# Layer 0 of a float32 decoder on one core: head pairs in five visits to TensorE, stick-breaking operands turned by DMA, sums in split form, and an opening in two tiles

## The edit

- The eight soft pairs of layer 0 are visited two at a time, in five visits (after halves 4, 12, 20, 28 and 36) in place of eleven; the even pairs use banks 0 and 1, the odd ones 2 and 3.
- The stick-breaking queries and keys are split into 16-bit words by VectorE, transposed by a DMA and merged (and the queries scaled) by ScalarE; the four `qkT` of TensorE for them go.
- The product with `tri` becomes two products with fp32r operands: ScalarE copies `t_buf` to `t_hi`, VectorE makes `t_lo`, both in a new step "rest" two halves after the scores. The product with `ones` stays float32.
- The two stick-breaking masks are applied to the two diagonal blocks of columns alone, and in place; the exponential reads the scores from PSUM.
- At the opening the first two tiles of xT are made first (`first_tiles`), then the first split, then the other two tiles; the second chunk comes in halves with semaphores of their own, and x's second part is loaded ahead of the first chunk's second half. TensorE multiplies zeros 11 times at the beginning where it did 15 times, and 18 times later where it did 12 times.

```diff
...
-GROUPS_A = ((4, 7, 11, 14, 17, 21, 24, 27, 31, 34, 37), (0, 1, 2, 3, 4, 5, 6, 7), 3, 7)
-FIRST_B = ((39, 42, 45, 48, 51, 54), FOUR, 2, 0)
-SLOTS24 = ((1, 5, 9, 13, 17, 21), FOUR, 2, 6)
-TURN_A = (7, 9, 11, 12, 14, 16, 17, 19)
+VISITS_A = (4, 12, 20, 28, 36)
+FIRST_B = ((39, 42, 45, 48, 51, 54), FOUR, 2)
+SLOTS24 = ((1, 5, 9, 13, 17, 21), FOUR, 2)
+TURN_A = (7, 8, 11, 12, 15, 16, 19, 20)
...
+def visit_steps(pv, qk):
+    gone, scored = min(pv, default=0), max(pv + qk) + 1
+    return ([("pv", j, gone, scored) for j in pv] + [("qk", j, gone, scored) for j in qk]
+            + [(what, j, gone, scored) for j in pv for what in ("hi", "lo")])
+def chain_steps(j, t, at, merge):
+    return [(what, j, 0, 0) for what, k in (("score", at), ("scale", at + 1), ("words", at + 2),
+                                            ("merge low", merge), ("merge high", merge + 1)) if k == t]
+def steps_a(t):
+    out = []
+    for i, v in enumerate(VISITS_A):
+        if v == t:
+            out += visit_steps([2 * i - 2, 2 * i - 1] if i else [], [2 * i, 2 * i + 1] if i < 4 else [])
+    for j in range(8):
+        v = VISITS_A[j // 2]
+        out += chain_steps(j, t, v + 2 * (j % 2), v + 4 + 2 * (j % 2))
+    return out
...
-    keep = np.concatenate([k > q, np.ones((P, P)), k > q], 1)
+    keep = k > q
     parts = {
         "b_keep": keep,
-        "b_mask": np.where(keep > 0, 0.0, NEG),
+        "b_mask": np.where(keep, 0.0, NEG),
...
-        def score_banks(j, kind):
-            b0 = 0 if kind == "soft" else 2 * (j % 2)
+        def score_banks(j):
+            b0 = 2 * (j % 2)
             return work_all[:, b0:b0 + 2, 0:S384]
-        def out_banks(j, kind):
-            b0 = 2 if kind == "soft" else 2 * (j % 2)
+        def out_banks(j):
+            b0 = 2 * (j % 2)
             return work_all[:, b0:b0 + 2, S384:NB]
-        def both(t):
-            return t.unsqueeze(1).broadcast_to([P, 2, S384])
+        def cut(t):
+            return t.rearrange("p h (b k) -> p h b k", k=P)[:, :, 0:3:2, :]
+        def for_cut(t):
+            return t[:, :].unsqueeze(1).unsqueeze(1).broadcast_to([P, 2, 2, P])
...
+        TURNS_B = ((19, (29, 31), 33, q_nat, qT, NA // 2), (33, (36, 37), None, k_nat, kT, NA // 2),
+                   (41, (49, 50), 51, q_nat, qT, NA // 2 + PAIRS), (51, (54, 55), None, k_nat, kT, NA // 2 + PAIRS))
...
+            def needed(x0, k):
+                return (first_lo, 1) if x0 + k == 0 else (xT_ready, x0 + k // 2 + 1)
...
-                        if k == 0 and kind == "stick":
-                            qkT(q_nat, qT, PLAIN_Q)
-                            qkT(k_nat, kT, PLAIN_K)
...
             e.begin()
+            e.first_tiles()
+            e.first_split(0)
             xT(0, 0)
-            e.first_split(0)
             e.first_split(1)
-            e.keep_busy(12)
+            e.keep_busy(18)
...
+                for words, merges, scale, src, dst, scored in TURNS_B:
+                    if t in merges:
+                        e.nat_merge(dst, merges.index(t), scored - n.pair.c)
+                    if t == scale:
+                        e.nat_scale(HD ** -0.5)
+                    if t == words:
+                        nat_words(src, True)
                 if t == 38:
-                    qkT(q_nat, qT, PLAIN_Q)
-                    qkT(k_nat, kT, PLAIN_K)
...
+            def in_halves(k, loaded, after_first=None):
+                for h in range(2):
+                    sp.dma_start(raw[:, k, h * HALF:(h + 1) * HALF].rearrange("p (t n) -> p t n", t=2),
+                                 first[2 * k + h][:, :, 0:NB]).then_inc(loaded if h == 0 else raw_loaded[k], 16)
+                    if h == 0 and after_first:
+                        after_first()
+                n.chunk.c += 1
+            in_halves(0, first_loaded, lambda: load_x(sp, 1))
...
-                columns(even_w_in[0], slice(first, first + NB), after=after({t: turn_weights for t in TURN_A}, [(k, 4 * i + k) for k in range(4)]))
-            out_projection(even_w_out[0])
+                columns(even_w_in[0], slice(first, first + NB), after=after({**{t: turn_weights for t in TURN_A}, **{t: turn_nat for t in (14, 21, 25)}},
+                              [(k, 4 * i + k) for k in range(4)]))
+            out_projection(even_w_out[0], {1: turn_nat})
...
+            def first_tiles():
+                act.wait_ge(xT_done, 1)
+                for kt in range(2):
+                    last = act.activation(xT_hi[:, kt, :], xT_banks(0, None)[0][:, kt * SEQ:(kt + 1) * SEQ],
+                                          ACT.Copy, scale=gains[:, kt:kt + 1])
+                last.then_inc(first_hi, 1)
...
+                if (what, kind) == ("rest", "stick"):
+                    if pair == NA // 2 + 1:
+                        act.wait_ge(big_loaded, 16 * len(BIG))
+                        act.activation(tri_r[:, :], c["tri"][:, :], ACT.Copy).then_inc(tri_made, 1)
+                    act.wait_ge(mid_ready, pair)
+                    act.activation(t_hi[:, :, :], t_buf[:, :, :], ACT.Copy).then_inc(thi_ready, 1)
                 if (what, kind) == ("mid", "stick"):
                     act.wait_ge(s_ready, pair)
-                    act.activation(p_buf[:, :, :], p_buf[:, :, :], ACT.Exp).then_inc(pt_ready, 1)
+                    act.activation(p_buf[:, :, :], score_banks(j), ACT.Exp).then_inc(pt_ready, 1)
...
+            def first_tiles():
+                dve.wait_ge(first_hi, 1)
+                for kt in range(2):
+                    last = dve.scalar_tensor_tensor(
+                        out=xT_lo[:, kt, :], in0=xT_banks(0, None)[0][:, kt * SEQ:(kt + 1) * SEQ],
+                        scalar=gains[:, kt:kt + 1], in1=xT_hi[:, kt, :].bitcast(F32), op0=ALU.mult, op1=ALU.subtract)
+                last.then_inc(first_lo, 1)
...
-                    dve.tensor_tensor(p_buf[:, :, :], score_banks(j, kind), both(c["b_mask"][:, :]),
+                    dve.tensor_tensor(cut(score_banks(j)), cut(score_banks(j)), for_cut(c["b_mask"]),
                                       ALU.add).then_inc(s_ready, 1)
...
-                    dve.tensor_tensor(t_buf[:, :, :], t_buf[:, :, :], both(c["b_keep"][:, :]),
+                    dve.tensor_tensor(cut(t_buf[:, :, :]), cut(t_buf[:, :, :]), for_cut(c["b_keep"]),
                                       ALU.mult).then_inc(mid_ready, 1)
+                if (what, kind) == ("rest", "stick"):
+                    dve.wait_ge(thi_ready, pair - NA // 2)
+                    dve.tensor_tensor(t_lo[:, :, :], t_buf[:, :, :], t_hi[:, :, :].bitcast(F32), ALU.subtract).then_inc(tlo_ready, 1)
...
-                keep_busy(15)
+                keep_busy(11)
...
-                    pe.wait_ge(mid_ready, pair)
+                    pe.wait_ge(tri_made, 1)
+                    pe.wait_ge(tlo_ready, pair - NA // 2)
                     pe.wait_ge(oT_ready, n.pair.value(gone))
-                    banks = score_banks(j, kind)
+                    banks = score_banks(j)
+                    for part in (t_hi, t_lo):
+                        for b in range(2):
+                            pe.matmul(banks[:, b, :], tri_r[:, :], part[:, b, :], start=False, stop=False,
+                                      skip_group_check=True)
                     for b in range(2):
-                        pe.matmul(banks[:, b, :], c["tri"][:, :], t_buf[:, b, :], start=False, stop=False,
-                                  skip_group_check=True)
                         last = pe.matmul(banks[:, b, P:SEQ], c["ones"][:, :], t_buf[:, b, SEQ:S384], start=False,
                                          stop=True, skip_group_check=True)
...
```

More of the change, by code:

```diff
@@ L33 @@
 NEG = -1e30
-PLAIN_Q, PLAIN_K = -1, -2
 S384 = 3 * P
@@ L101, in loop, with steps_at @@
                 v.i, v.c, v.per = None, c + rounds * k, 0
-def steps_at(slots, k, kind):
-    at, pairs, lag, merge = slots
+def steps_at(slots, k):
+    at, pairs, lag = slots
     visit, later = [], []
@@ L112, in steps_at @@
         if t == k:
[L113 to L116, removed]
+            visit = [("mid", mid, gone), ("pv", pv, gone), ("qk", qk, gone), ("hi", pv, gone)]
         if t + 1 == k:
             later += [("scale", qk, gone), ("lo", pv, gone)]
[L119 to L123, removed]
-    return [step for step in visit + later if step[1] is not None]
+        if t + 2 == k:
+            later += [("rest", qk, gone)]
+    return [step for step in visit + later if step[1] is not None]
+def visit_steps(pv, qk):
[14 more added lines that the diff above has]
+    return out
 def steps_c(g, t, last):
@@ L132, in steps_c @@
     second = 11 if last else 13
-    visits = [(1, at - 2, at), (second, at, at + 2)] + ([(21, at + 2, None)] if last else [])
-    chains = (1, 5, second, second + 3)
-    merges = (6, 9, second + 5, second + 8)
     out = []
[L137 to L148, removed]
+    if t == 1:
+        out += visit_steps([at - 2, at - 1] if g else [], [at, at + 1])
+    if t == second:
```

(75 more changed lines are left out.)

54 lines of the change are left out of this document (29 added, 25 removed).

## The program it belongs to

```python
D_MODEL, SEQ, DEPTH, HEAD_DIM = 2048, 256, 2, 64     # 16 soft heads, 16 stick-breaking heads in layer 0
# layer 0
h = rmsnorm(x, attn_norm[0]); proj = h @ even_w_in   # qa, ka, va (soft) and qb, kb, vb (stick-breaking)
oa = softmax over a window of 128, with sinks and ALiBi, of rmsnorm(qa) @ rmsnorm(ka).T
z = qb @ kb.T * dh ** -0.5                           # stick-breaking
log_keep = where(key < query, log_sigmoid(-z), 0.0)
between = cumsum(log_keep, reverse=True) - log_keep
ob = where(key < query, exp(log_sigmoid(z) + between), 0.0) @ vb
x = x + concatenate([oa, ob]) @ even_w_out
x = x + swiglu(rmsnorm(x, ffn_norm[0]))
# layer 1: dilated attention with 32 heads, then another swiglu; all matrices float32
```

## Baseline

| | |
|---|---|
| time, median of 3 (lowest to highest) | 2167.43 us (2166.84 to 2167.81) |
| profiled execution: its time, its span | 2167.02 us, 2165.0 us |
| TensorE busy | 2159.6 us (100%) |
| VectorE, ScalarE busy | 1244.6 us (57%), 1072.2 us (50%) |
| waits of TensorE in the first 420 us | 1.2 us for the zeros, 0.7 us for the first `w_lo` |
| granted TensorE clock | 9 tenths or more in every fortieth of the span |
| chain that ended last | 99% TensorE |
| HBM read | 408.54 MB, 190 GB/s over the span |

### Profiler output for the unedited kernel

The page is one execution under the profiler, slowest core; times in us unless marked ns, Lnnn a source line. Parts: engine busy times, 40 slices in busy tenths (PEclk is TensorE's granted clock), DMA queues, the critical chain, the costliest instruction groups (busy, mean ns, idle before and its releaser), DMA issues.

```text
span 2165.0 us, 27671 instructions
## 1 busy us (share of the span) xinstructions
PE 2159.6 (100%) x10061; PEld 1782.7 (82%) x10061; DVE 1244.6 (57%) x1615; ACT 1072.2 (50%) x1440; POOL 49.1 (2%) x29
## 2 busy tenths in 40 slices
PE   9999999999999999999999999999999999999999
PEld 8877888888888888888888888888888888888887
DVE  5764556555555555555667676765555555555555
ACT  6676446434443444444556676654444444444443
POOL 1100000000000000000010101000000000000000
PEclk9999999999999999999999999999999999999999
DMA  8784445666666665555576768656666666665553
GB/s 280 211 246 135 165 149 183 204 208 208 203 203 203 212 205 196 192 192 190 173 231 212 242 221 250 215 188 195 211 192 208 206 209 196 212 207 193 193 194 136
DMA packets 276388, 436.76 MB, mean 202 GB/s; under 512 B 109184, under 2 KB 111968, under 8 KB 265568
## 3 DMA queue, kind: packets, MB, share of 16 engines
q1 hardware_dynamic: 228032, 424.25, 59.8%
q10 hardware_dynamic: 47968, 11.58, 2.8%
q0 software_dynamic: 320, 0.02, 0.0%
HBM read 408.54 MB, written 2.10 MB: 190 GB/s over the span
## 4 chain that ended last, share of the span: by engine, by line
PE 99%; DVE 0%; ACT 0%; issue 0%; DVEq 0%; ACTq 0%
PE acc L1269 28%; PE acc L1271 28%; PE acc L1270 28%; PE work L1270 4%; PE work L1271 4%; PE work L1269 4%; PE work L1369 1%; PE work L1403 1%; PE work L1317 1%; PE work L1378 0%; PE acc L1258 0%; PE work L1410 0%; PE work L1380 0%; DVE x L1202 0%; PE work L1413 0%; DVE xT_lo L1056 0%
## 5 line engine op out<-in xcount | busy, mean ns | idle before, releaser
L831 ACT ACTIVATE w_hi<-raw 128x1024 fp32r<-128x1024 f32 x756 | 794.6, 1059 | 846.0 <-PE acc L1271 843.4
L1024 DVE TENSOR_TENSOR w_lo<-raw,w_hi 128x1024 fp32r<-128x1024 f32 x756 | 916.0, 1222 | 495.7 <-ACT w_hi L831 495.1
L1269 PE MATMUL acc<-w_hi,xT_hi 128*128 128x512 f32 (+1 forms) x2080 | 810.2, 390 | 0.7 <-DVE w_lo L1024 0.7
L1271 PE MATMUL acc<-w_hi,xT_lo 128*128 128x512 f32 (+1 forms) x2080 | 806.2, 388 | 0.0
L1270 PE MATMUL acc<-w_lo,xT_hi 128*128 128x512 f32 (+1 forms) x2080 | 806.0, 387 | 0.0
L1269 PEld LDWEIGHTS acc<-w_hi,xT_hi 128*128 128x128 f32 x2080 | 390.6, 188 | 83.6 <-DVE w_lo L1024 2.1
L1271 PEld LDWEIGHTS acc<-w_hi,xT_lo 128*128 128x128 f32 x2080 | 390.6, 188 | 80.4
L1270 PEld LDWEIGHTS acc<-w_lo,xT_hi 128*128 128x128 f32 x2080 | 390.7, 188 | 79.0
L1269 PE MATMUL work<-w_hi,stage_hi 128*128 128x512 f32 x352 | 137.0, 389 | 0.0
L1271 PE MATMUL acc<-w_hi,stage_lo 128*128 128x512 f32 x352 | 137.0, 389 | 0.0
L1270 PE MATMUL work<-w_lo,stage_hi 128*128 128x512 f32 x352 | 136.9, 389 | 0.0
(11 more groups left out here) (113 smaller groups left out, 1186.3 us busy)
## 6 DMA issues: line engine op xcount, KB each, us to landing
raw<-in_ffn_w_gate_dram SPq DMA_DIRECT2D x88, 1024.0 KB, 5.1
raw<-in_ffn_w_up_dram SPq DMA_DIRECT2D x88, 1024.0 KB, 5.1
raw<-in_ffn_w_down_dram SPq DMA_DIRECT2D x88, 1024.0 KB, 4.7
raw<-in_odd_w_in_dram SPq DMA_DIRECT2D x48, 1024.0 KB, 5.7
raw<-in_even_w_in_dram SPq DMA_DIRECT2D x33, 1024.0 KB, 5.7
raw<-in_even_w_out_dram SPq DMA_DIRECT2D x16, 1024.0 KB, 4.9
raw<-in_odd_w_out_dram SPq DMA_DIRECT2D x16, 1024.0 KB, 6.8
bias<-in_bias_dram SPq DMA_DIRECT2D x24, 384.0 KB, 4.1
```

What stands on the lines that cost most here:

```text
L831: act.activation(w_hi[:, s, :], raw[:, r // 2, (r % 2) * HALF:(r % 2 + 1) * HALF], ACT.Copy).then_inc(hi_ready, 1)
L1024: dve.tensor_tensor(w_lo[:, s, :], raw[:, r // 2, (r % 2) * HALF:(r % 2 + 1) * HALF], w_hi[:, s, :].bitcast(F32), ALU.subtract).then_inc(l ...
L1269: pe.matmul(out_ps, x_hi, wh, start=start, stop=False)
L1271: return pe.matmul(out_ps, x_lo, wh, start=False, stop=stop)
```

## Timing with the edit

The edit hardly moved the run time (-0.14%).

The changed kernel takes 2163.9 us (median of 18; 2162.98 to 2165.11) against 2167.19 us of the kernel before in the same runs; the ratio is 0.9986, with a 95% interval of 0.9979 to 0.9992. That is 3.3 us less where 10 us less were forecast: outside the range given, and a change within 0.2%.

A forecast was written before the change was run, and what follows sets the result against it. TensorE, busy for the whole span, was taken as the bound; 3.5 + 1.1 + 4.7 + 1.3 = 10.6 us less gave 2156.8 us, left at 2157.2 us for late sums. Range 2154.5 to 2161.5 us, 8 times in 10.

The forecast's parts named there:

- transposes of stick-breaking queries and keys by DMA: Stick-breaking queries and keys: two sets of transposes, with the change back to fp32r, leave TensorE, 3.5 us less.
- triangle product in split form: Stick-breaking sums: two fp32r products replace each 0.64 us triangle product, 0.29 us less each, 4.7 us for sixteen.
- six visits fewer: Soft pairs of layer 0: entering a visit costs TensorE 0.1 us plus as much, so some 1.1 us less.
- opening: Start of the kernel: two tiles first takes half of ScalarE's and VectorE's work off the path, 1.3 us counted.
- stops at the stick-breaking sums: Stick-breaking sums: the split may come late now and then, so the forecast is 2157.2 us, not 2156.8 us.
- The estimate of 0.175 us for an fp32r product of 384 columns: Triangle product: each fp32r product of 384 columns takes 0.175 us, estimated from 0.23 us for 512 columns.
- The rival of the prediction: Eight stick-breaking pairs: longer sums chain and held DMA queues stop TensorE about 1.5 us each, 2169 us; slower given 0.02.

## Afterwards

### Why the prediction was wrong

The main cause of the small gain is the visits of two soft pairs. They were to save 1.1 us and cost 4.4 us, because they made TensorE stop, in a stage where it had never waited. With the eleven single visits put back and all else as changed, the kernel took 2160.43 us against 2163.9 us, 3.5 us less, and every stop of that stage was gone. The 4.4 us are read from the two traces, from the first soft visit to the first stick-breaking scores: 116.42 us (62.02 to 178.44) with double visits, 112.04 us (63.15 to 175.19) with single ones. Over the whole of these two executions less of it is left, since in the single-visit one the weights' products began 1.16 us later; that lies in the opening, which is told below.

The forecast was 2157.2 us, a sum of four gains of 10.6 us in all. Term by term:

| term | forecast | measured |
|---|---|---|
| transposes of stick-breaking queries and keys by DMA | 3.5 us less | 3.6 us less |
| triangle product in split form | 4.7 us less | 4.6 us less |
| six visits fewer | 1.1 us less | 4.4 us more |
| opening | 1.3 us less | 0.9 us less in the profiled execution; two other kernels with the same opening had it, four did not |
| stops at the stick-breaking sums | 0.4 us | 1.2 us more, one stop |

3.6 + 4.6 - 4.4 + 0.9 - 1.2 = 3.5 us less. In the two traces the lead is 3.4 us at 325 us, behind all of these terms, and 3.15 us at the last product; the medians differ by 3.3 us.

**What TensorE no longer does was sized rightly.** With single visits, from the end of the last soft output to the first stick-breaking scores the kernel took 5.67 us (169.52 to 175.19) where the kernel before took 7.46 us (169.30 to 176.76): 1.79 us for one set of transposes, 3.6 for two. (The second set gave 1.78 us: 8.40 us from the end of the outputs before it to the scores behind it, where the kernel before took 10.18 us.) The sums of a pair take 1.25 us in place of 1.83 us, 0.58 less, and for eight pairs 4.6 us. The estimate of 0.175 us for an fp32r product of 384 columns, scaled from 512 columns, was met.

**The step that failed is the one on the visits: it counted only the switches between number formats that go away (six visits at some 0.19 us), and did not ask whether VectorE and ScalarE would be in time.** They are busy for 57% and 50% of the span before, which says nothing about it. TensorE itself does save something, and more than was counted. Values and scores of one pair took 1.66 us in a visit of the kernel before (93.36 to 95.02), so two such visits 3.32 us; one visit of the changed kernel with two pairs took 2.97 us (85.44 to 88.41), 0.35 us less. But both pairs' steps on VectorE (the outputs' low parts, scores, scaling, words) now fall into the five halves behind a visit and none into the three after, and a split of the next weights stands between them in program order. The kernel before, whose visits were single, took 113.83 us from the first soft visit to the first stick-breaking scores (62.93 to 176.76). The changed one took 116.42 us, 2.6 us more, although 1.79 us of transposes are gone from that stretch. So the double visits cost 4.4 us, and by the comparison with the single-visit kernel above the same.

**How the stops come about.** The transposes of the second group of soft queries, after half 15, waited for the maxima of the fourth pair. VectorE had made these at 99.3 us and TensorE stood from 96.87 to 99.40 us. The same wait stood in the kernel before and in the kernel with single visits put back, and there it held nothing up. In the profiled execution of the changed kernel the granted clock behind the stop was 0.55 for 3.8 us, the transposes took 1.56 in place of 0.87 us, and five products about 0.2 us more each, so that the stop cost about 4.3 us, of which only 2.53 are idle time. But in the kernel that differs only by having the copy for the sums ahead of a merge, a stop of the same 2.53 us was followed by a granted clock of 1.00 and cost 2.7 us. The slow stretch is thus not in every execution.

With the wait narrowed to the pair whose banks are overwritten the stop was gone, and the stretch from the first soft visit to the first stick-breaking scores took 113.83 us: 2.6 us less than with the wide wait, 1.8 us more than with single visits. By the times it is 1.8 us (2162.1 us against 2163.9) out of 3.5. So the one wide wait, once a double visit had made its maxima late, carries half of the 4.4 us or somewhat more. The rest came back or stayed as waits for split weights, which grew from 1.7 to 2.6 us and which single visits took away altogether. In the trace VectorE makes these weights late because it first does an attention step of the odd pair, for which it waits 1.18 us on ScalarE. Starting the odd pair's steps one half later, beside the narrowed wait, halved the waits for weights to 1.3 us, but that kernel took 2176.62 us: three transposing DMAs landed after 6.2 to 6.8 us, too late for the next visit, and TensorE waited 10.2 us in three stops for the merged probabilities. Since these stops also gave VectorE time, the halving shows little. What it does show is that the double visits have hardly any slack on either side.

**The rival of the prediction had the right kind and the wrong place.** It told of stops of 1.5 us at each of the eight stick-breaking pairs, from the longer chain of the sums and from the queues held for transposing DMAs, 2169 us for the whole kernel. One pair of eight had such a stop, of 1.38 us: on ScalarE the copy that starts the split stood behind a merge of 1.39 us. With the copy ahead of the merge the stop was gone but for 0.14 us, and the time between the two sums fell from 12.57 to 11.33 us. The transposing DMAs of the stick-breaking queries cost TensorE nothing in the soft stage: with single visits it took 106.37 us from the first visit to the end of the last output with them, as the kernel before did without. Nor did TensorE wait for those DMAs later.

**The opening gained less because the path moved onto TensorE itself.** Taking half of ScalarE's and VectorE's work off it was right: the first split weights were ready at 9.93 us. But TensorE multiplied zeros until 10.8 us and then transposed the next part of x, as the change orders it, and began at 11.66 us, where the kernel before began at 12.58. In six more kernels with the same opening the first product began twice at 11.56 and 11.72 us, and four times at 12.33 to 12.82 us. In the late four the very first products of zeros went more slowly: between 4.80 and 6.40 us TensorE did 8 or 9 products, in the other three 12 to 14, so that the first transposes of x began at some 6.5 us and not at 5.6 to 5.8 us. The granted clock reads 1.00 in that stretch in all of them, so the records do not show what made the pace differ. A gain of 0.9 us is thus not there in every execution.

**The account closes.** With single visits and the copy ahead of the merge the kernel took 2158.99 us, 8.1 us less than the 2167.11 us of the kernel before in the same runs. That is the 3.6 and 4.6 us of the two terms that were right, with nothing of the opening (its profiled execution began the weights' products at 12.48 us, that of the kernel before at 12.58 us).

### What to carry to other kernels

When a saturated engine is visited less often with more work each time, its own saving is the small term. Lay out, visit by visit, what the helping engines must do in program order before the next thing they owe it, and compare that with the time they have; a busy share of 57% says nothing about it. A stop of some microseconds on TensorE is to be priced with a slow stretch behind it that may or may not come (4.3 us or 2.7 us for a stop of 2.53 us), and a filler of dummy products sized from rows, since it becomes the path itself when it is too long.

### What the runs showed of the hardware

- After a stop of 2.53 us the granted clock was 0.55 over 3.8 us in one profiled execution and stayed at 1.00 in another. Over all executions of the two kernels with this stop, 16 of 28 have a mean granted clock of 0.999; all 31 of the four kernels in which it was removed or filled with products have 1.000. After the stop of 1.38 us at the sums it stayed at 1.00, and products of 512 columns came 0.23 us apart again.
- A float32 product of 128 columns shows as two and cost 0.223 us (4.91 us for 22); the product of 384 columns with the triangle cost 0.64 us in float32 and 0.175 us in fp32r, so splitting one operand into two parts and multiplying twice (0.35 us) is still nearly twice as fast.
- The same transposing DMA of 128x1536 16-bit words landed after 3.2 to 4.8 us, and after 6.2 to 6.8 us in the three cases where it was issued 0.94 us behind a 1 MB load of weights. The page "DMA: Bandwidth & Descriptors" of the Trainium skill, in its section on the DMA transpose, gives 2-byte types only as a constraint (on the path that it calls the ucode transpose). This kernel keeps to that by splitting float32 into 16-bit words, and no run here tries a wider type. The splitting and merging cost VectorE 1.29 us and ScalarE twice 1.39 us for each 128x1024 operand.
